# Other places for the up-weight units and for the modulation's row sums in an MLP pipeline

## The diff under test

All up units get a place of their own in the orders of VectorE and ScalarE, and in that of the load queue (`mlp_loads`): unit 0 of the next chunk goes behind p5, the addition of p7 and p2 instead of directly behind unit 3; unit 1 is no longer interleaved with the parts of p2 and p5 but stands behind them; unit 2 goes from before p4 to behind p3's weights. In chunk 0 the part of p1 comes before `second_sum`. The tables deal the 64 row sums 13, 19, 19, 13 over the chunks, where they were 15, 23, 23, 3. Both MLPs use these orders; only the first has the row sums.

```diff
@@ -103,10 +103,10 @@
 NT_1, NT_2, NT_CTX, NT_3, NT_4 = 0, 4, 8, 10, 14
 MOD_TILES, CTX_TILES = 6 * KT, 2 * KT
 MOD_SUMS = MOD_TILES + CTX_TILES
-MOD_AFTER = (("s2", 1), ("+p2", 1), ("p6w", 1), ("p6", 1), ("s4", 1), ("u2", 2), ("p4w", 1), ("p4", 1), ("+p6", 1),
-             ("p3w", 1), ("p3", 1), ("+p4", 2), ("p1w", 2), ("p1", 1), ("s3", 1), ("+p3", 1), ("p7w", 1), ("p7", 1),
-             ("u3", 1), ("u0", 1))
-MOD_FIRST = (("top", 2), ("p1w", 3), ("u2", 4), ("p1", 1), ("s3", 1), ("p7w", 1), ("p7", 1), ("u3", 1), ("u0", 1))
+MOD_AFTER = (("s2", 1), ("+p2", 1), ("p6w", 1), ("p6", 1), ("s4", 1), ("p4w", 1), ("p4", 1), ("+p6", 1),
+             ("p3w", 1), ("u2", 2), ("p3", 1), ("+p4", 1), ("p1w", 1), ("p1", 1), ("s3", 1), ("+p3", 1), ("p7w", 1),
+             ("p7", 0), ("u3", 1), ("p5w", 0))
+MOD_FIRST = (("top", 2), ("p1w", 3), ("u2", 2), ("p1", 1), ("s3", 1), ("p7w", 1), ("p7", 1), ("u3", 1), ("p5w", 1))
 
 
 def mod_sums(i, name):
@@ -725,35 +725,35 @@
                 mods = wm_upto if b is M1 else (lambda i, name: None)
                 for i in range(NCH):
                     if i:
+                        mods(i, "s2")
                         up_half(b, i, 2)
-                        mods(i, "s2")
-                        mods(i, "p6")
-                        mods(i, "u2")
-                        up_half(b, i, 3)
-                        mods(i, "p4w")
+                        mods(i, "s4")
                         if i < FAST:
                             load_b11(b, i)
-                            mods(i, "p3w")
+                            mods(i, "+p6")
                             load_b22(b, i)
                         else:
-                            mods(i, "p3w")
+                            mods(i, "+p6")
                             plain_unit(b, 0, 2)
                             plain_unit(b, 0, 3)
+                        mods(i, "p3w")
+                        up_half(b, i, 3)
+                        mods(i, "p3")
+                        mods(i, "+p4")
                     if i < FAST:
                         if i:
-                            mods(i, "+p4")
-                        mods(i, "p1")
-                        mods(i, "p7w")
+                            mods(i, "p1w")
+                        mods(i, "+p3" if i else "s3")
                         load_b21(b, i)
-                        mods(i, "u3")
+                        mods(i, "p7")
                         up_half(b, i + 1, 0)
-                        mods(i, "u0")
-                        up_half(b, i + 1, 1)
+                        mods(i, "p5w")
                         if i + 1 < FAST:
                             load_b12(b, i + 1)
                         else:
                             plain_unit(b, 0, 0)
                             plain_unit(b, 0, 1)
+                        up_half(b, i + 1, 1)
                 for e in range(UQ):
                     plain_unit(b, 1, e)
 
@@ -1233,19 +1233,19 @@
                     if i:
                         relu_2(b, i - 1, 7)
                         part_high(b, i - 1, "p2")
-                        up_high(b, i, 1, [0])
                         part_high(b, i - 1, "p5")
-                        up_high(b, i, 1, [1])
                     relu_2(b, i, 0)
                     if i:
+                        up_high(b, i, 1)
                         down_high(b, i - 1, "p6")
                         part_high(b, i - 1, "p6")
                     relu_2(b, i, 1)
-                    up_high(b, i, 2)
                     if i:
                         down_high(b, i - 1, "p4")
                         part_high(b, i - 1, "p4")
                         down_high(b, i - 1, "p3")
+                    up_high(b, i, 2)
+                    if i:
                         part_high(b, i - 1, "p3")
                     relu_2(b, i, 2)
                     if 0 < i < FAST:
@@ -1261,9 +1261,9 @@
                         relu_2(b, i, 4)
                         up_high(b, i, 3)
                         relu_2(b, i, 5)
-                        up_high(b, i + 1, 0)
                         down_high(b, i, "p5")
                         down_high(b, i, "p2")
+                        up_high(b, i + 1, 0)
                         relu_2(b, i, 6)
                     else:
                         up_high(b, i, 3)
@@ -2496,11 +2496,10 @@
                     if i:
                         part_low(b, i - 1, "p2")
                         h_sum(b, i - 1, "s1b")
-                        up_low(b, i, 1, [0])
                         part_low(b, i - 1, "p5")
-                        up_low(b, i, 1, [1])
                         h_sum(b, i - 1, "s2")
                         mods(i, "s2")
+                        up_low(b, i, 1)
                         add_product(b, i - 1, "p2")
                         mods(i, "+p2")
                         down_low(b, i - 1, "p6")
@@ -2509,9 +2508,6 @@
                         mods(i, "p6")
                         h_sum(b, i - 1, "s4")
                         mods(i, "s4")
-                    up_low(b, i, 2)
-                    mods(i, "u2")
-                    if i:
                         down_low(b, i - 1, "p4")
                         mods(i, "p4w")
                         part_low(b, i - 1, "p4")
@@ -2520,6 +2516,9 @@
                         mods(i, "+p6")
                         down_low(b, i - 1, "p3")
                         mods(i, "p3w")
+                    up_low(b, i, 2)
+                    mods(i, "u2")
+                    if i:
                         part_low(b, i - 1, "p3")
                         mods(i, "p3")
                     if i == FAST:
@@ -2530,13 +2529,16 @@
                             did(ins, kept_merged if m else merge_step)
                     if i:
                         add_product(b, i - 1, "p4")
+                        mods(i, "+p4")
                     if i < FAST:
                         if i:
-                            mods(i, "+p4")
                             down_low(b, i, "p1")
                             mods(i, "p1w")
-                        second_sum(b, i)
+                        if i:
+                            second_sum(b, i)
                         part_low(b, i, "p1")
+                        if i == 0:
+                            second_sum(b, i)
                         mods(i, "p1")
                         h_sum(b, i, "s3")
                         mods(i, "s3")
@@ -2549,11 +2551,11 @@
                         mods(i, "p7")
                         up_low(b, i, 3)
                         mods(i, "u3")
-                        up_low(b, i + 1, 0)
-                        mods(i, "u0")
                         down_low(b, i, "p5")
+                        mods(i, "p5w")
                         add_product(b, i, "p7")
                         down_low(b, i, "p2")
+                        up_low(b, i + 1, 0)
                         h_sum(b, i, "s1a")
                         continue
                     dve.wait_ge(b.added, added_n(FAST - 1, "p4"))
```

## The computation

```python
# x: 512 tokens x 1024, all in float32
# block 1, its last lines
hn = rmsnorm(x, mlp_norm_g)
hid = jnp.square(jax.nn.relu(jnp.einsum('bsd,df->bsf', hn, w_up)))   # 1024 -> 4096
x = x + jnp.einsum('bsf,fd->bsd', hid, w_down)                       # 4096 -> 1024
...
# block 2, its first lines; w_mod is 1024 x 6144
mod_x = (jax.nn.silu(c) @ w_mod[l] + b_mod[l])[:, None, :]
mod_c = jax.nn.silu(c_ctx) @ w_mod[l] + b_mod[l]
sh1, sc1, gt1, sh2, sc2, gt2 = jnp.split(mod_x, N_MOD, axis=-1)
csh1, csc1, cgt1, csh2, csc2, cgt2 = jnp.split(mod_c, N_MOD, axis=-1)
h_x = _modulate(x, g_pre_mix[l], sh1, sc1)
h_c = _modulate(ctx, g_pre_mix[l], csh1, csc1)
...
y_x = _sq_relu_mlp(_modulate(x, g_pre_mlp[l], sh2, sc2), w_mlp_in[l], w_mlp_out[l])
x = x + gt2 * _rmsnorm(y_x, g_post_mlp[l])
```

## Where the time went without the edit

| what | value |
| --- | --- |
| time, median of 3 (lowest to highest) | 1158.26 us (1156.41 to 1159.14) |
| profiled execution: its own time, its span | 1156.93 us, 1155.0 us |
| TensorE busy | 1128.8 us, 98% |
| VectorE busy | 794.1 us, 69% |
| ScalarE busy | 530.8 us, 46% |
| row sums of the modulation (L2379) | 64, 78.1 us, 1220 ns each, from 254.0 to 489.6 us |
| HBM read | 153.99 MB |

### Its profile

One profiled execution on the slowest core, in us unless ns is written; L12 is line 12 of the kernel. 1 busy time (PEld: TensorE's weight loads), 2 busy tenths in 40 slices (PEclk: granted clock), 3 DMA queues, 4 the chain that ended last, 5 costly groups with the idle time before them and its releaser, 6 DMA issues.

```text
span 1155.0 us, 15889 instructions
## 1 busy us (share of the span) xinstructions
PE 1128.8 (98%) x5973; PEld 916.6 (79%) x5973; DVE 794.1 (69%) x1154; ACT 530.8 (46%) x888; POOL 68.8 (6%) x59
## 2 busy tenths in 40 slices
PE   7999999998999999999999999999999999999997
PEld 6877776697888877788798886678988888888886
DVE  6786567778798888874778334857765637547735
ACT  7755344544543642544541112854555345445431
POOL 0000000000000100100000002500000000000000
PEclk9999999999999999999999999999999999999999
DMA  9412211237878799653425221025356465455301
GB/s 314 138 57 74 74 38 56 74 134 224 227 233 251 229 304 285 192 137 94 159 70 183 82 73 44 24 93 180 82 160 161 120 166 153 110 146 145 110 1 73
DMA packets 90765, 157.94 MB, mean 137 GB/s; under 512 B 7202, under 2 KB 40002, under 8 KB 90690
## 3 DMA queue, kind: packets, MB, share of 16 engines
q1 hardware_dynamic: 75106, 123.24, 32.2%
q0 software_dynamic: 9792, 18.88, 9.7%
q10 hardware_dynamic: 5792, 14.83, 3.9%
HBM read 153.99 MB, written 2.14 MB: 135 GB/s over the span
## 4 chain that ended last, share of the span: by engine, by line
PE 70%; DVE 16%; DMA 6%; issue 4%; ACT 3%; SPq 0%; ACTq 0%; DVEq 0%
PE gemm L1452 14%; PE gemm L1454 14%; PE gemm L1453 14%; DVE junk L2379 4%; DMA wm<-in_w_mod_turned 4%; PE gemm L1809 3%; PE gemm L1811 3%; PE gemm L1810 3%; DVE w_lo L2403 2%; DMA raw_u<-in_w_up 2%; PE gemm L1510 2%; PE aux L1700 1%; PE gemm L1740 1%; PE aux L1959 1%; PE aux L1809 1%
## 5 line engine op out<-in xcount | busy, mean ns | idle before, releaser
L1452 PE MATMUL gemm<-xt_hi,w_hi 128*128 128x512 f32 (+1 forms) x704 | 255.1, 362 | 3.5 <-DVE x L2462 3.2
L1454 PE MATMUL gemm<-xt_hi,w_lo 128*128 128x512 f32 (+1 forms) x704 | 254.2, 361 | 0.0
L1453 PE MATMUL gemm<-xt_lo,w_hi 128*128 128x512 f32 (+1 forms) x704 | 254.0, 361 | 0.0
L1452 PEld LDWEIGHTS gemm<-xt_hi,w_hi 128*128 128x128 f32 x704 | 133.1, 189 | 24.7 <-issue 4.2
L1454 PEld LDWEIGHTS gemm<-xt_hi,w_lo 128*128 128x128 f32 x704 | 133.0, 189 | 20.2
L1453 PEld LDWEIGHTS gemm<-xt_lo,w_hi 128*128 128x128 f32 x704 | 133.1, 189 | 20.0
L1206 ACT ACTIVATE h<-gemm 128x512 f32<-128x512 f32 x64 | 38.1, 595 | 168.6 <-PE gemm L1454 152.6
L2394 DVE TENSOR_TENSOR w_lo<-raw_u,w_hi 128x1024 fp32r<-128x1024 f32 x56 | 66.8, 1220 | 66.4 <-ACT w_hi L1162 66.2
L1809 PE MATMUL gemm<-w_hi,part_hi 128*128 128x512 f32 x240 | 93.5, 390 | 0.9 <-issue 0.9
L1810 PE MATMUL gemm<-w_lo,part_hi 128*128 128x512 f32 x240 | 93.4, 389 | 0.0
L1811 PE MATMUL gemm<-w_hi,part_lo 128*128 128x512 f32 x240 | 93.4, 389 | 0.0
(11 more groups left out here) (308 smaller groups left out, 2119.2 us busy)
## 6 DMA issues: line engine op xcount, KB each, us to landing
wm<-in_w_mod_turned SPq DMA_DIRECT2D x46, 512.0 KB, 4.8
w_raw<-in_w_in SPq DMA_DIRECT2D x31, 512.0 KB, 4.9
raw_u<-in_w_up SPq DMA_DIRECT2D x28, 512.0 KB, 5.2
raw_u<-in_w_mlp_in SPq DMA_DIRECT2D x28, 512.0 KB, 3.8
raw_x<-in_w_down POOLq DMA_DIRECT2D x18, 512.0 KB, 8.4
raw_x<-in_w_mlp_out POOLq DMA_DIRECT2D x18, 512.0 KB, 7.3
w_raw<-in_w_out SPq DMA_DIRECT2D x16, 512.0 KB, 3.8
raw_y<-in_w_down SPq DMA_DIRECT2D x16, 512.0 KB, 6.6
```

Source lines behind the costliest of these rows:

```text
L1452: pe.matmul(bank, lh, rh, start=(k == 0), stop=False)
L1453: pe.matmul(bank, lh, rl, start=False, stop=False)
L1454: mm = pe.matmul(bank, ll, rh, start=False, stop=(k == KT - 1))
```

## Forecast, written ahead of the run

TensorE was taken to bound both MLPs, so only its gaps count: 3.6 + 3.2 + 1.7 = 8.5 us gained, 0.5 us allowed against it, giving 1158.3 - 8.0 = 1150.3 us, range 1147.5 to 1155.5 us.

## On the chip

The edit hardly moved the run time (+0.27%).

The changed kernel takes 1161.1 us (median of 22 runs, 1157.1 to 1165.1); the kernel before took 1158.1 us over as many runs beside it. The ratio is 1.0027 with a 95% interval of 1.0017 to 1.0038: slower by about 3 us.

The account below looks back on a forecast made before the run.

Parts of the forecast that it names:

- TensorE bounds the MLP: Both MLPs: TensorE works nearly without a gap, so the change can give only the sum of its few gaps.
- nothing changes in the second MLP: Second MLP: it has no such waits as the first, so the change gives nothing there.
- waits of 3.3 us at p1: Chunk 0, near 273 us: two sums and the second sum go behind p1's part, so the wait goes; 3.6 us with similar gaps.
- 2.7 us at the addition of p7: Chunk end: p5, the addition and p2 hide unit 0's transfer, so the bank comes free in time; 3.2 us in all.
- the dip of 1.7 us: First MLP: the gap lowered TensorE's granted clock, costing 1.7 us, which should come back as well.
- the forecast 8.5 us: First MLP: the whole gain before the allowance, 3.6 + 3.2 + 1.7 us.
- the term against the gain: Last chunk: ten more sums, about 12 us of VectorE work, with 0.5 us allowed for new small waits.
- The strongest way to the other side: Last chunk: VectorE falls 12 us behind, TensorE waits and its clock falls; about 1162 us; slower by over 0.2%: chance 0.05.

## Looking back

### Why the prediction was wrong

The forecast was 1150.3 us, a gain of 8 us; measured were 1161.1 us, 3 us slower than before.

The main cause of the measured outcome: the change moved two row sums of the modulation, with unit 2 of the up-weights, on VectorE from before the weights of product p4 to behind those of p3, and their tiles of w_mod to a later place in the load queue. p4's weights are the end of a chain through a transfer that starts when p6's weights are done. The moved work was what VectorE did during that transfer. After the move VectorE stands still for 3.6 + 3.9 us there and makes the same work later, in front of p3's part (the low part of the product's other factor), of the additions that free p3's banks, and of p1's part, where TensorE waits for it. The number that shows it: in a kernel with the new dealing and all units but unit 0 in their old places on VectorE and ScalarE, putting just the two sums (and the loads of their tiles) back before p4's weights took it from 1159.4 to 1147.9 us. The way there from the other side agrees. The new dealing of the sums alone took 1147.7 us; with unit 2 and the two sums moved as well, beside the changed load queue and chunk 0's new order, it was 1156.5 us. That order, and the queue but for the tiles of the two sums, are also in the kernel of 1147.9 us, so they are not what costs. Unit 2's own place isn't either, as long as the sums stand behind p3's weights: putting unit 2 back there made the kernel 1.0 us slower with unit 1 moved (1161.1 to 1162.1 us) and 2.2 us slower with unit 1 back (1157.2 to 1159.4 us).

The second cause is unit 1: no longer between the parts of p2 and p5, it leaves two gaps of 1.2 us on VectorE, so p6's weights are done 14.8 instead of 12.3 us after p2's part begins, and the transfer for p4 starts that much later. Of the 10.8 us of gaps after, 5.2 stand at p4 and 5.6 at p3 and p1. Putting unit 1 back took those at p4 to 1.5 us and the changed kernel from 1161.1 to 1157.2 us.

Point by point:

- That TensorE bounds the MLP and that only its gaps count was right. Its gaps and its clock's dip add up to 9.3 us before and 12.5 us after, and the times differ by 3 us. That nothing changes in the second MLP was right too: from 860 to 1115 us TensorE is busy for 255.00 of 255 us in both kernels, at a clock of 1.00, though the units' new places hold there as well. It has no row sums.
- That the waits of 3.3 us at p1 and 2.7 us at the addition of p7, and the dip of 1.7 us, go away was right: none of them is there any more. The size was of the right order: against the forecast 8.5 us, the new dealing alone, with all orders as before, took 1147.7 us, 10.8 us less than the kernel before beside it, and the gaps and dip in its profile fell by 8.6 us, from 9.3 to 0.7.
- The reasons given for these two were not what it took. The first was said to need two sums and the second sum behind p1's part; two sums fewer in front of the part were enough. The second was said to be unit 0's new place, which hides its transfer behind p5, the addition and p2. With unit 0 in its old place and only the dealing changed, VectorE stood still for 8.30 us for it, and TensorE did not wait. With unit 0 moved and the other units and the two sums back, the kernel took 1147.9 us, the same. So that the forecast gain exists owes something to luck: it comes with the dealing, which the forecast counted only as a risk in the last chunk and as two sums less before p1.
- The step that failed is the term against the gain: "the last chunk, which gets ten more sums, ... I allow 0.5 us for new small waits there". It looked for the harm in the dealing and put no price at all on the moves of unit 1 and of unit 2 with its two sums. The ten sums in the last chunk cost nothing in the old orders: 0.7 us of gaps and no dip are left there. With the moves, which the sum had at zero, it is 10.8 us of gaps and 1.7 us of dip, and 1161.1 instead of 1147.7 us. The sign of the result hangs on this missing term. The kernel before had a sign of it that the sum left out: its 0.88 us wait at p4, at the end of the very chain that the moves touch.
- The strongest way to the other side was named as VectorE falling behind in the last chunk, 1162 us. The time is near that, and in part the way too: 4.5 us of gaps and the dip of 1.7 us stand in the last chunk. But the ten sums alone do not make it, as the dealing alone shows no such lag, and four of the seven waits, 6.4 us of them, stand before the last chunk's row of products.
- The timeline of the kernel before shows the two sums at 410.4 and 414.2 us, between p6's weights and p4's, the latter done at 417.7 us. They looked like work in the way; they were filling a transfer. The Trainium skill, "Perfetto Trace Analysis", section "Tensor Engine Instruction (MATMUL, LD_WEIGHTS)", calls VectorE's and ScalarE's queues strict FIFO. The trace agrees: VectorE stood still for 3.86 us in front of p4's second half, with the two sums and other work behind it in its order.

What stays open: how the cost of the two sums divides between their place on VectorE and the later place of their tiles in the load queue; the two were only moved together. In the kernel with units 1 and 2 back and the two sums not, VectorE also stood 2.0 to 2.2 us for a tile of w_mod behind p3's part in each of the three rows, and with the sums and their tiles back it did not, so the queue has some share. No run had the new orders with the old dealing, so it is not known how much of their cost needs the ten sums in the last chunk. Unit 2 was not moved without its sums, nor was unit 0 tried alone without the new dealing.

### What to carry to other kernels

On an engine that works in order, a piece of work in front of a late input can be free: ask of every piece that is to be moved what the engine would wait for in its place, and what will then stand behind it. Price each move of a change on its own, also those that seem only to tidy up; here one part was worth over 10 us, and with it in place the others cost 13. And when a bottleneck engine gets ahead by a few microseconds, look for the next chain that ends just behind the old gap: here a wait of 0.88 us at p4 was its sign.

### What the runs showed of the hardware

A gap of TensorE sometimes brought a dip of the granted clock and sometimes not. From 255 to 548 us of the eight kernels no gap of up to 1.92 us was followed by one. Of the longer gaps, those of 2.67 us (kernel before, ending at 472.8 us), 2.63 us (kernel after, 506.6 us), 2.71 us (with unit 1 back, 520.2 us) and 1.95, 1.97 and 2.87 us (with unit 2 back alone) were each followed by 1.7 us of lost clock, and those of 3.25 us (before, 276.7 us), 2.61 us (after, 418.8 us) and 2.11 us (with units 1 and 2 back and the two sums not, 442.9 us) by none. In three-microsecond windows the clock fell to 0.54 of 2.4 GHz at the lowest after these. After the longest gap, 3.74 us (in the same kernel as the last, 520.8 us), it fell to 0.50, the lower of the two levels, and 3.4 us were lost. A gap saved is thus worth its length and, at times, 1.7 to 3.4 us more.

Behind chunk 1 of the changed kernel the two adding transfers into raw_x, of 512 KB each, landed 9.0 and 12.9 us after their issue, among the loads of w_mod. In the kernel of 1147.9 us they took 9.6 and 13.5 us, so it is not a longer transfer that makes the changed kernel slow.
